# Inverse roots of key norms and output norm by logarithm and exponential on ScalarE

### What does this kernel compute?

```python
kk = (k * p['k_k']).reshape(hs)
kk = kk / jnp.maximum(jnp.linalg.norm(kk, axis=-1, keepdims=True), 1e-12)
...
S, y = wkv_scan(S0, r, decay, k, v, kk, a)
mu = jnp.mean(y, axis=-1, keepdims=True)
var = jnp.mean(jnp.square(y - mu), axis=-1, keepdims=True)
y = ((y - mu) * lax.rsqrt(var + LNX_EPS)).reshape(B, T, R_WIDTH) * p['lnx_w'] + p['lnx_b']
...
y = (y + bonus.reshape(B, T, R_WIDTH)) * g
```

### What does the change do?

The root on ScalarE becomes a logarithm, and a second pass on ScalarE takes the exponential of minus half of it, in place, for all four pairs once the four logarithms are done. The reciprocal on VectorE goes. In the key stage the maximum with 1e-12 and the product become one instruction (a minimum of the inverse with 1e12, times the key), and the four exponentials stand ahead of `ada_row(4)` in ScalarE's stream. `eps1`, now the bias of the key logarithms, is set to 1e-37.

```diff
             def kk_root(p):
                 act.wait_ge(kk_n2, p + 1)
-                act.activation(BV[:, p, 0:NP_], psum[:, 2 * (p % 2), :], ACT.Sqrt)
-                act.activation(BV[:, p, NP_:], psum[:, 2 * (p % 2) + 1, 0:NSM], ACT.Sqrt).then_inc(kk_norm, 1)
+                act.activation(BV[:, p, 0:NP_], psum[:, 2 * (p % 2), :], ACT.Ln, bias=eps1)
+                act.activation(BV[:, p, NP_:], psum[:, 2 * (p % 2) + 1, 0:NSM], ACT.Ln, bias=eps1).then_inc(kk_norm, 1)
+
+            def kk_inverse(p):
+                act.wait_ge(kk_norm, p + 1)
+                act.activation(BV[:, p, :], BV[:, p, :], ACT.Exp, scale=-0.5).then_inc(kk_norm, 1)
...
             kk_root(2)
             kk_root(3)
+            for p in range(NPAIR):
+                kk_inverse(p)
             ada_row(4)
             ada_part(6)
             ada_row(5)
...
             for p in range(NPAIR):
                 act.wait_ge(ln_var, p + 1)
-                act.activation(khat[:, p, 0:NP_], psum[:, 4 + 2 * (p % 2), :], ACT.Sqrt, bias=epsx, scale=1.0 / HD)
-                act.activation(khat[:, p, NP_:], psum[:, 5 + 2 * (p % 2), 0:NSM], ACT.Sqrt, bias=epsx, scale=1.0 / HD).then_inc(ln_sd, 1)
+                act.activation(khat[:, p, 0:NP_], psum[:, 4 + 2 * (p % 2), :], ACT.Ln, bias=epsx, scale=1.0 / HD)
+                act.activation(khat[:, p, NP_:], psum[:, 5 + 2 * (p % 2), 0:NSM], ACT.Ln, bias=epsx, scale=1.0 / HD).then_inc(ln_sd, 1)
+            for p in range(NPAIR):
+                act.wait_ge(ln_sd, p + 1)
+                act.activation(khat[:, p, :], khat[:, p, :], ACT.Exp, scale=-0.5).then_inc(ln_sd, 1)
...
-            then(dve.memset(eps1, EPS))
+            then(dve.memset(eps1, 1e-37))
...
-                dve.wait_ge(kk_norm, p + 1)
-                then(dve.tensor_scalar(BV[:, p, :], BV[:, p, :], 1e-12, None, ALU.max))
-                then(dve.reciprocal(BV[:, p, :], BV[:, p, :]))
-                then(dve.tensor_tensor(KK[:, p, :], KK[:, p, :], BV[:, p, :], ALU.mult))
+                dve.wait_ge(kk_norm, NPAIR + p + 1)
+                then(dve.scalar_tensor_tensor(KK[:, p, :], BV[:, p, :], 1e12, KK[:, p, :], ALU.min, ALU.mult))
...
             for p in range(NPAIR):
                 y = YT[:, p, :]
-                dve.wait_ge(ln_sd, p + 1)
-                then(dve.reciprocal(khat[:, p, :], khat[:, p, :]))
+                dve.wait_ge(ln_sd, NPAIR + p + 1)
                 then(dve.tensor_tensor(y, y, khat[:, p, :], ALU.mult))
```

### What does the profiler show before the change?

One profiled execution on the slowest core, in us unless ns is written; L12 is line 12 of the kernel. 1 busy time (PEld: TensorE's weight loads), 2 busy tenths in 40 slices (PEclk: granted clock), 3 DMA queues, 4 the chain that ended last, 5 costly groups with the idle time before them and its releaser, 6 DMA issues.

```text
span 2028.3 us, 32968 instructions
## 1 busy us (share of the span) xinstructions
PE 1807.5 (89%) x12181; PEld 1200.2 (59%) x12181; DVE 646.3 (32%) x1279; ACT 403.4 (20%) x950; POOL 329.7 (16%) x545
## 2 busy tenths in 40 slices
PE   3899988699997699999799999889999999999967
PEld 0577732288883365555476754667666666666632
DVE  2421017534414655444000023841111111111147
ACT  1111014211112233444100001211111111111121
POOL 4000000054300200333000000002222222222210
PEclk9899997689976799999899999999999999999988
DMA  9112025300010505998802040239999999999976
GB/s 299 51 63 94 17 86 201 127 2 2 3 22 17 216 26 175 333 331 292 305 1 83 1 157 10 70 116 400 393 376 383 386 374 392 391 385 380 383 250 245
DMA packets 125607, 397.48 MB, mean 196 GB/s; under 512 B 29746, under 2 KB 31796, under 8 KB 103865
## 3 DMA queue, kind: packets, MB, share of 16 engines
q1 hardware_dynamic: 100218, 333.52, 43.6%
q0 software_dynamic: 25280, 62.46, 8.8%
HBM read 382.16 MB, written 36.54 MB: 206 GB/s over the span
## 4 chain that ended last, share of the span: by engine, by line
PE 71%; DMA 12%; DVE 10%; ACT 3%; issue 3%; SPq 1%; POOL 0%; ACTq 0%; DVEq 0%; POOLq 0%
PE psum L2489 11%; PE psum L2343 9%; DMA arena<-in_w_exp_up 9%; PE psum L1879 9%; PE psum L2354 3%; PE psum L2494 3%; PE psum L2519 3%; PE psum L2232 2%; PE psum L2286 2%; PE psum L1899 2%; PE psum L2248 2%; PE psum L2525 2%; PE psum L2250 2%; PE psum L2017 1%; SPq L392 1%
## 5 line engine op out<-in xcount | busy, mean ns | idle before, releaser
L2489 PE MATMUL psum<-arena 128*128 128x256 f32 x1024 | 231.5, 383 | 7.4 <-DMA arena<-in_w_exp_up 6.4
L2489 PEld LDWEIGHTS psum<-arena 128*128 128x128 f32 x1024 | 192.4, 190 | 58.2 <-issue 30.1
L2343 PE MATMUL psum<-arena 128*128 128x288 f32 x768 | 191.7, 412 | 14.5 <-DMA arena<-in_w_in 9.5
L1879 PE MATMUL psum<-arena 128*128 128x292 f32 (+1 forms) x736 | 184.4, 412 | 0.3 <-ACT arena L805 0.3
L2343 PEld LDWEIGHTS psum<-arena 128*128 128x128 f32 x768 | 148.1, 193 | 57.9 <-issue 15.1
L1879 PEld LDWEIGHTS psum<-arena 128*128 128x128 f32 (+1 forms) x736 | 137.4, 187 | 47.2 <-issue 5.5
L685 POOL TENSOR_TENSOR arena<-arena 64x256 f32<-64x256 f32 x102 | 75.1, 737 | 469.2 <-DVE arena L1350 421.7
L1739 DVE TENSOR_TENSOR arena<-arena,psum 128x256 f32<-128x256 f32 x64 | 22.8, 356 | 333.0 <-ACT arena L1117 333.0
L2494 PE MATMUL psum<-arena 128*64 128x256 f32 x1024 | 117.7, 379 | 2.1 <-issue 1.0
L2519 PE MATMUL psum<-arena 128*128 128x512 f32 x256 | 115.2, 592 | 0.0
L2494 PEld LDWEIGHTS psum<-arena 128*64 128x64 f32 x1024 | 84.3, 134 | 45.5 <-issue 23.6
(11 more groups left out here) (489 smaller groups left out, 2645.9 us busy)
## 6 DMA issues: line engine op xcount, KB each, us to landing
arena<-in_w_exp_gate SPq DMA_DIRECT2D x64, 1024.0 KB
arena<-in_w_exp_up SPq DMA_DIRECT2D x64, 1024.0 KB
arena<-in_w_exp_down SPq DMA_DIRECT2D x64, 1024.0 KB, 10.9
arena<-in_cache_v POOLq DMA_DIRECT2D x128, 256.0 KB, 5.6
arena<-in_cache_k SPq DMA_DIRECT2D x128, 256.0 KB, 5.5
arena<-in_w_ada SPq DMA_DIRECT2D x12, 2048.0 KB, 22.4
arena<-in_w_in SPq DMA_DIRECT2D x10, 2048.0 KB, 8.4
arena<-ykD SPq DMA_DIRECT2D x3, 3072.0 KB, 17.4
```

The lines of the kernel that those rows point to most:

```text
L1879: ins = pe.matmul(psum[0:M, banks[k], 0:NCOL // 2], w[:, c, :], hT[:, c, NCOL // 2 * k:NCOL // 2 * (k + 1)], start=(c == 0), stop=(c == DC ...
L2343: ins = pe.matmul(psum[:, b0 + half, 0:NT // 2], w[:, a, col], src[:, a, NT // 2 * half:NT // 2 * (half + 1)], start=(a == 0), stop=(a == ...
L2489: ins = pe.matmul(psum[:, 2, EFF * k:EFF * k + EFF], hgT[0][:, c, :], wgu[0][:, k, c, :], start=(c == 0), stop=(c == DC - 1))
```

### What were the times without the change?

| what | value |
|---|---|
| time, median of 3 runs | 2031.86 us (2029.8 to 2033.24) |
| profiled execution, its own time | 2030.01 us |
| profiled execution, span of the trace | 2028.3 us |
| busy: TensorE matmul, VectorE, ScalarE, GpSimd | 1807.5, 646.3, 403.4, 329.7 us |
| chain that ended last, share by engine | TensorE 71%, DMA 12%, VectorE 10%, ScalarE 3%, issue 3% |
| stretch 655 to 690 us: TensorE, VectorE, ScalarE busy | 13.52, 29.62, 8.16 us |
| stretch 318 to 396 us: TensorE, VectorE, ScalarE busy | 56.69, 53.31, 28.50 us |
| ScalarE table loads | 15, each 1.283 us; among them one ahead of the exponential at L833 (293.80 us) and one ahead of the logarithm at L834 (295.80 us) right behind it |

### Did it help?

Faster: a run takes 0.67% less time than it did.

| | before | after |
|---|---|---|
| time, median of 5 runs | 2031.86 us (2028.27 to 2034.32) | 2020.58 us (2013.16 to 2022.29) |
| ratio after to before | | 0.9933, 95% interval 0.9912 to 0.9954 |
| profiled execution: time, span | 2030.01, 2028.3 us | 2013.16, 2011.5 us |
| busy: TensorE matmul, VectorE, ScalarE | 1807.5, 646.3, 403.4 us | 1810.3, 614.2, 409.7 us |

The kernel is faster. The ratio puts the gain at 2031.86 x 0.0067, 13.6 us, with 9.3 to 17.9 us as its interval; the medians differ by 11.3 us. The profiled execution after is the shortest of its five, so the two spans differ by more (16.8 us) than either figure.

The account below looks back on a forecast made before the run. VectorE was taken to bound the output stage: 8.1 us there and a 1.28 us table load made 9.4 us, the key stage counted 0, and 2031.9 - 9.4 gave 2022.5 us, range 2018.5 to 2028.

Parts of the forecast that it names:

- VectorE bounds the output stage, and a pair falls from 6.78 to 3.0 us: Output stage: VectorE works without a gap through four pairs; without the reciprocal four take 12.0 us, which saves 8.1 us.
- VectorE starts behind a table load and one exponential, 2.0 us after the last logarithm: Output stage: last logarithm ends at 663.13 us, VectorE starts at about 665.15 us, after 1.28 and about 0.7 us.
- The table load ahead of the first softmax goes, 1.28 us: End of output stage: the exponential's table is already loaded, so the load at 686.05 us leaves the path.
- Sum of the stage: Output stage: VectorE's earlier end, 8.1 us, and the dropped table load, 1.28 us, give 9.4 us.
- All that follows moves with this point: Behind the output stage: everything waits for the first softmax and moves earlier with it.
- The key stage counts 0, from 2 us gained to 3 us lost: Key stage: four reciprocals, 15 us of VectorE, go, but a later weight load takes over the wait; little reaches the end.
- The load was to start 4.5 us later: Key stage: exponentials ahead of the row copy delay the load issued at 333.44 us; it lands at about 347 us.
- the blocks behind it were taken to cost the same: Key stage: behind the second pair's sum the path goes on through conditioning blocks, each waiting 8.65 us for weights.
- The way to a loss: Key and output stages: delayed load loses 5 us or more, unmoved loads eat 9.4 us; about 2037 us; slower 0.03.
- 3.5 forecast: Key stage: VectorE delivers the second pair, whose sum TensorE takes at 344.63 us, some 3.5 us earlier.

Follow-up runs that it names:

- key part alone: Against the kernel before, only the key norms take logarithm and exponential, the output norm keeps root and reciprocal: 2027.66 us, ratio 0.9984.
- output part alone: Against the kernel before, only the output norm takes logarithm and exponential, the key norms keep root and reciprocal: 2021.2 us, ratio 0.9947.

### Why was the prediction right in the output stage and too low in the sum?

The main cause of the measured gain (11.3 us by the medians, 13.6 us by the ratio) is the output stage: with the output norm alone on logarithm and exponential the kernel took 2021.2 us against 2031.42, ratio 0.9947, and in its trace the way from the last centred pair to the first transposed softmax takes 25.0 us instead of 34.6. Two things make it up. VectorE's four reciprocals of 3.75 us left the path, less the later start behind a table load and an exponential. And the exponential's table is already loaded when the softmax comes.

The step that failed is the key stage, put at 0 in a forecast of 9.4 us; by the ratio the time after is 2018.2 us, just under the forecast range of 2018.5 to 2028 us. With the key norms alone on logarithm and exponential the kernel took 2027.66 us against 2031.42, ratio 0.9984 (0.9967 to 1.0000), a gain of 3.3 us with an interval from 0 to 6.7.

- *VectorE bounds the output stage, and a pair falls from 6.78 to 3.0 us.* Right: 3.01 us in the trace after.
- *VectorE starts behind a table load and one exponential, 2.0 us after the last logarithm.* Right: 2.1 us. Of 15 us of reciprocals removed, 8.5 us reached the end of the stage (31.0 to 22.5 us); the rest went into the later start, since the first pair used to begin while the other roots were still running.
- *The table load ahead of the first softmax goes, 1.28 us.* Right: from the row maximum to the first transposed softmax 2.3 us instead of 3.6. Sum of the stage: 9.4 us forecast, 9.8 us in the two profiles.
- *All that follows moves with this point.* Right: from the first transposed softmax to the end 1339.4 us before and 1337.9 after, in single executions.
- *The key stage counts 0, from 2 us gained to 3 us lost.* This is the term that was mis-sized; the stage became 1.5 us shorter in the profile of the full change and 2.8 us with the key part alone. The mechanism in it was right: the exponentials, placed ahead of a row copy, hold back the weight load of conditioning block 7, and that load replaces VectorE as what the block waits for. Two sizes in it were off. The load was to start 4.5 us later and started 3.7 us later, which is the table load and the four exponentials (1.28 + 2.41 us); so block 7 starts 18.1 us after the first logarithm, and 17.9 us with the key part alone, instead of 18.7. And the blocks behind it were taken to cost the same. They did not: from block 7's start to the recurrence the profiles lose another 0.9 and 2.1 us. In the chain that ended last TensorE's work for blocks 7, 9 and 11 takes 20.3 us, and 19.4 us with the key part alone, instead of 21.1, mostly because the row sums behind the products no longer run wholly at the lower clock level: that of block 7 took 1.70 us at a granted clock of 0.50 before and 1.20 us at 0.77 after, 0.86 us at 1.00 with the key part alone. The two weight loads on the chain, 8.65 and 8.19 us before, give 0.4 to 0.6 us more. Why the clock rose earlier no run isolates: with the output part alone, where block 7 waits for VectorE as before, it did not (1.70 us at 0.50).
- *The way to a loss: the later weight load pushes every later block, 5 us or more, and the attention waits for loads that don't move.* It did not come: held back 3.7 us, the load still landed in time for block 7 to start 0.6 us earlier than before (VectorE's pair came 3.0 us earlier, 3.5 forecast), and the output stage's gain reached the end.

Output and key part together give 0.9947 x 0.9984 = 0.9931, where 0.9933 was measured. So of the 1.9 to 4.2 us by which the forecast was short, the larger part lies, as far as these runs show, in the key stage (1.5 us in the profile, 3.3 us by the ratio) and some 0.4 us in the output stage. These are sizes under the spread of single runs (the kernel before went from 2023.03 to 2037.7 us in 24), so the exact size of the key term stays open; that it is a gain rests on two traces and on an interval that ends at no gain.

What the forecast did not see is how much the key stage had to give. With all reciprocals kept, and only the two sums that wait for them moved behind a later block on TensorE, the kernel took 2021.72 us, ratio 0.9959: nearly as much as the output part. Some 3 us of the 8.9 us that its key stage lost in the profile came from a higher clock in the last block and 4.5 us from the wait. VectorE's work itself did not set the end of that stage; that TensorE's instruction stream waited for it, with independent blocks standing behind, did. The change shortened that wait and lengthened another, by putting its four exponentials ahead of the row copy: with the copy put first, the weight load went out 3.6 us earlier, and the stage was 2.5 us shorter in its profile, though the time (2016.78 us) could not be told from that of the change. No run has the change and the moved sums together.

### What carries over to other kernels?

Removing a long operation from an engine pays where that engine's run of work ends the stage and the next stage waits for its last item. It pays the sum of what was removed, less the time by which the engine now starts later (here 15 us less 6.7). Where the engine only holds another's stream through one early wait, moving the waiting instruction behind independent work can bring as much as making the engine faster, or more (here ratio 0.9959 against 0.9984). And instructions added to an engine delay everything that stands behind them there: look for a copy or a store among those that releases a transfer.

### What did the runs show of the hardware that was not expected?

The reciprocal on VectorE cost 3.75 us for 128 x 576 elements of fp32, a product of the same size 0.76 us and four exponentials of that size on ScalarE together 2.41 us. In the output stage a logarithm of 128 x 512 elements took 0.69 us, as the root did. So for these tiles the inverse root through logarithm and exponential took far less engine time.

A switch of tables cost 1.30 us in all: load at 657.22, next activation at 658.52 us. The Trainium skill ("ScalarE: Activation LUTs", section "What ACT_TABLE_LOAD costs") gives 1283 ns for the load, with which the trace agrees, and a drain of about 1380 ns on top, which this stretch does not show.

The same TensorE work ahead of any changed instruction took different times in different executions: sixteen matmuls of a conditioning block 3.42 us in the profile before, in a stretch of granted clock 0.55, and 1.92 us after, at 1.00. Such differences in the two blocks ahead of the first root put the first roots of the six profiles 8.7 to 12.0 us behind the same sigmoid, a spread of the size of the key part's gain: two profiles are compared from the first changed instruction on, not from the start.
